# A two-layer streaming trunk on one core: a new order of GpSimd's transfers at the entry to attention, and query norm rows spread by TensorE

## The diff under test

GpSimd's list is reordered: group 3's key rows are no longer stored before the cached keys of group 0 are loaded, but after its values are loaded; the turned keys of group 0 are loaded before group 3's value rows are stored; three waits on the count of chunks used space these out. The waits of ScalarE and VectorE for the key stores move (ScalarE's to its first high part of the outputs). In place of the trip of the norm rows through DRAM, TensorE multiplies each of the four rows (partitions 0, 32, 64, 96) by a matrix with ones in just these rows, each product in one row quarter of the array and with all 128 columns, into four PSUM banks, from which VectorE scales the queries. The events `A`, `B`, `b` take slots 3 and 4 (16 further for the next group) in place of 3, 4 and 5.

```diff
--- before.py
+++ after.py
@@ -1771,7 +1771,6 @@
         val_blk = sb("val_blk", [P, BLOCKS, P], F32, pf)
         rs2 = sb("rs2", [P, T], F32, pf)
         kr_dram = nc.dram_tensor("key_norm_scratch", (GROUPS, GRP, T), F32, kind="Internal").ap()
-        qr_dram = nc.dram_tensor("query_norm_scratch", (GROUPS, GRP, TQ), F32, kind="Internal").ap()
         kT_dram = nc.dram_tensor("kT_scratch", (GROUPS, P, GRP, T), F32, kind="Internal").ap()
 
         PAD7 = 368
@@ -1881,7 +1880,8 @@
                 wait(pool, k_final, g + 1)
                 settled(own, cell[:, :])
                 pool.dma_start(kT_dram[g.value], kb[:, :, :]).then_inc(kT_out, 16)
-                store_rows(pool, g, "k", key_blk, k_out)
+                if g.a < GROUPS - 1:
+                    store_rows(pool, g, "k", key_blk, k_out)
 
             pool.wait_ge(lf_taken, 1)
             for name, t0, t1, src in (("p", 0, P, lf_out[:, 0, :]), ("p", P, 256, lf_out[:, 1, :]),
@@ -2226,7 +2226,8 @@
         mxs, sms = sb("mxs", [P, 4], F32, p4), sb("sms", [P, 4], F32, p4)
         qf, q_sq = sb("qf", [P, GRP, TQ], F32, p4), sb("q_sq", [P, GRP, TQ], F32, p4)
         PT = sb("PT", [P, 512], F32, p4)
-        qn, qR = sb("qn", [P, 4, TQ], F32, p4), sb("qR", [P, GRP, TQ], F32, p4)
+        qn = sb("qn", [P, 4, TQ], F32, p4)
+        pick, pad_pick = sb("pick", [P, P], F32, p4), sb("pad_pick", [P, GRP * TQ - P], F32, p4)
         qT = sb("qT", [P, GRP, TQ], F32, p4)
         pad_q = sb("pad_q", [P, PAD_Q], F32, p4)
         PT2, PTs = sb("PT2", [P, GRP, BW], F32, p4), sb("PTs", [P, 4, P], F32, p4)
@@ -2241,10 +2242,10 @@
         pad_y = sb("pad_y", [P, 3 * D - KD * TQ], F32, p5)
         p5.close()
         (xb_hi_made, xb_lo_made, F_high, F_low, sel_made, kc_landed, kt_landed, v_landed,
-         q_norm, q_root, q_rows, q_final, max_ready, probs_ready, max_new, probs_new, zg_made, oz_hi_made,
+         q_norm, q_root, max_ready, probs_ready, max_new, probs_new, zg_made, oz_hi_made,
          oz_ready, use_ready, y_stored) = (sem("a_" + n) for n in (
              "xb_hi_made", "xb_lo_made", "F_high", "F_low", "sel_made", "kc_landed", "kt_landed",
-             "v_landed", "q_norm", "q_root", "q_rows", "q_final", "max_ready",
+             "v_landed", "q_norm", "q_root", "max_ready",
              "probs_ready", "max_new", "probs_new", "zg_made", "oz_hi_made", "oz_ready", "use_ready", "y_stored"))
         use_free = [sem(f"use_free{b}") for b in range(4)]
 
@@ -2253,11 +2254,11 @@
 
         ATTEND = {5: "X0 Y", 6: "E0 EY", 7: "N0 NY X1", 8: "T0 TY E1 z", 9: "OY O0 N1 X2", 10: "T1 E2", 11: "O1 N2 X3",
                   12: "T2 E3", 13: "O2 N3", 14: "T3", 15: "O3"}
-        QUERIES = {0: "q K0", 1: "r n K1", 2: "f", 3: "A s K2", 4: "B K3", 5: "b"}
-
-        ATTEND_1 = {**ATTEND, 5: "b X0 Y"}
-        BESIDE = {0: {**QUERIES, **ATTEND_1}, 1: {**QUERIES, **ATTEND_1, 16: "q", 17: "r n", 18: "f", 19: "A", 20: "B s", 22: "b"},
-                  2: {1: "K0 K1", 2: "K2 K3", **ATTEND, 16: "q", 17: "r n", 18: "f", 19: "A", 20: "B s", 22: "b"},
+        QUERIES = {0: "q K0", 1: "r n K1", 2: "f", 3: "B s K2", 4: "b K3"}
+
+        ATTEND_1 = ATTEND
+        BESIDE = {0: {**QUERIES, **ATTEND_1}, 1: {**QUERIES, **ATTEND_1, 16: "q", 17: "r n", 18: "f", 20: "B s", 21: "b"},
+                  2: {1: "K0 K1", 2: "K2 K3", **ATTEND, 16: "q", 17: "r n", 18: "f", 20: "B s", 21: "b"},
                   3: {1: "K0 K1", 2: "K2 K3", **{k - 1: e for k, e in ATTEND.items()}}}
         BESIDE[3][7], BESIDE[3][8] = "T0 TY E1", "z OY O0 N1 X2"
         PARTS_NEXT = {1: "H0 H1", 2: "H2 H3"}
@@ -2302,7 +2303,7 @@
         for *_, events in order:
             for g, e in events:
                 USE[g, e] = uses
-                uses += {"q": 1, "X": 1, "Y": 2, "T": 2 if e != "TY" else 1, "O": 1}.get(e[0], 0)
+                uses += {"q": 1, "B": 4, "X": 1, "Y": 2, "T": 2 if e != "TY" else 1, "O": 1}.get(e[0], 0)
 
         def use(g, e, k=0):
             return USE[g, e] + k
@@ -2365,13 +2366,16 @@
             pool.wait_ge(used, C_FOX)
             settled(own, cell[:, :])
             kc_load(0)
-            store_rows(pool, Count(GROUPS - 1), "v", val_blk, v_out)
             pool.wait_ge(kT_out, 16 * GROUPS)
             kt_load(0)
+            store_rows(pool, Count(GROUPS - 1), "v", val_blk, v_out)
             pool.wait_ge(fox_set, 2)
             pool.wait_ge(v_out, ROW_STORES * GROUPS)
-            pool.wait_ge(k_out, ROW_STORES * GROUPS)
+            pool.wait_ge(used, C_FOX + 11)
             v_load(0)
+            pool.wait_ge(used, C_FOX + 13)
+            store_rows(pool, Count(GROUPS - 1), "k", key_blk, k_out)
+            pool.wait_ge(used, C_FOX + 18)
             for g in range(1, GROUPS):
                 pool.wait_ge(blk_made, BLK_KC + GRP * g)
                 settled(own, cell[:, :])
@@ -2389,7 +2393,7 @@
         def fox_scalar(act):
             def take_q(g, n, j, tile):
                 if g and j == 3:
-                    act.wait_ge(q_final, g)
+                    freed(act, use(g - 1, "B", GRP - 1))
                 for m in range(2):
                     u = tile + m
                     wait(act, used, n + 1)
@@ -2400,16 +2404,6 @@
             def inverse_norms(g):
                 act.wait_ge(q_norm, 2 * g + 1)
                 act.activation(qn[:, 1, :], qn[:, 0, :], ACT.Sqrt).then_inc(q_root, 1)
-
-            def rows_out(g):
-                act.wait_ge(q_norm, 2 * g + 2)
-                act.dma_start(qr_dram[g], qn[0:P:32, 2, :]).then_inc(q_rows, 16)
-
-            def rows_back(g):
-                act.wait_ge(q_rows, 32 * g + 16)
-                if g:
-                    act.wait_ge(q_final, g)
-                act.dma_start(qR[:, :, :], qr_dram[g].unsqueeze(0).to_broadcast([P, GRP, TQ])).then_inc(q_rows, 16)
 
             def exps(g, x):
 
@@ -2459,16 +2453,14 @@
                 freed(act, use(g, f"O{m}"))
                 if m == 0 and 0 < g < LAST_G:
                     wait(act, used, LAST_OUT[g - 1] + 1)
+                if m == 0 and not g:
+                    act.wait_ge(k_out, ROW_STORES * GROUPS)
                 hi = oe_hi if g == LAST_G else oz_hi
                 act.activation(hi[:, m, :], zg[:, m, :], ACT.Copy).then_inc(oz_hi_made, 1)
 
             def event(g, e):
                 if e == "n":
                     inverse_norms(g)
-                elif e == "A":
-                    rows_out(g)
-                elif e == "B":
-                    rows_back(g)
                 elif e == "z":
                     silu_z(g)
                 elif e == "EY":
@@ -2495,7 +2487,6 @@
                         act.activation(F2[0:BH, :], F_row[:, :], ACT.Copy).then_inc(F_high, 1)
                     if j == 7:
 
-                        act.wait_ge(k_out, ROW_STORES * GROUPS)
                         act.wait_ge(kT_out, 16 * GROUPS)
                 if kind == "Q" and j in (3, 7):
                     take_q(g, n, j, tile)
@@ -2512,8 +2503,6 @@
 
             def q_terms(g):
                 written(dve, use(g, "q"))
-                if g:
-                    dve.wait_ge(q_rows, 32 * g)
                 u = use(g, "q")
                 dve.tensor_tensor(qn[:, 0, :], aux[u % 4][:, 0:TQ], rs2[:, META:T], ALU.mult).then_inc(use_free[u % 4], 1)
                 freed(dve, u)
@@ -2543,11 +2532,11 @@
 
             def q_scaled(g):
 
-                dve.wait_ge(q_rows, 32 * (g + 1))
                 for x in range(GRP):
-                    ins = dve.scalar_tensor_tensor(qT[:, x, :], qf[:, x, :], g_qk[:, 1, GRP * g + x:GRP * g + x + 1],
-                                                   qR[:, x, :], ALU.mult, ALU.mult)
-                ins.then_inc(q_final, 1)
+                    u = use(g, "B", x)
+                    written(dve, u)
+                    dve.scalar_tensor_tensor(qT[:, x, :], qf[:, x, :], g_qk[:, 1, GRP * g + x:GRP * g + x + 1],
+                                             aux[u % 4][:, 0:TQ], ALU.mult, ALU.mult).then_inc(use_free[u % 4], 1)
 
             def maxima(g, x):
                 u = use(g, f"X{x}")
@@ -2648,8 +2637,12 @@
                 dve.memset(F2[:, :].bitcast(F32), 0.0).then_inc(fox_set, 1)
 
             def set_rows():
+                dve.wait_ge(blk_made, BLK_V + 2 * GROUPS)
                 own.done(dve.memset(minus[:, :], 0.0))
+                own.done(dve.memset(pick[:, :], 0.0))
                 own.wait()
+                for r in range(0, P, 32):
+                    own.done(dve.memset(pick[r:r + 1, :], 1.0))
                 for buf in (Pf, Ps):
                     own.done(dve.memset(buf[:, :], 0.0))
                 own.done(dve.tensor_scalar(minus[0:BH, :], ident[0:BH, 0:BH], -1.0, None, ALU.mult))
@@ -2671,7 +2664,6 @@
                         set_rows()
                     if j == 7:
 
-                        dve.wait_ge(k_out, ROW_STORES * GROUPS)
                         dve.wait_ge(kT_out, 16 * GROUPS)
                     if j == 2:
```

(13 more changed lines are left out.)

## The program it belongs to

```python
def shared_kv(x, kv_norm_g, w_kvf, b_f, k_norm_g):
    kvf = rmsnorm(x, kv_norm_g) @ w_kvf
    k = rmsnorm(kvf[..., :B_WIDTH].reshape(bsz, seq, B_HEADS, B_HEAD_DIM), k_norm_g)
    v = kvf[..., B_WIDTH:2 * B_WIDTH].reshape(bsz, seq, B_HEADS, B_HEAD_DIM)
...
def fox_attend(q, f_q, q_pos, k, v, f_k, k_pos):
    s = jnp.einsum('bqhd,bkhd->bhqk', q, k).astype(jnp.float32) * (B_HEAD_DIM ** -0.5)
    s = s + jnp.transpose(f_q, (0, 2, 1))[..., :, None] - jnp.transpose(f_k, (0, 2, 1))[..., None, :]
    s = jnp.where(k_pos[None, :] <= q_pos[:, None], s, -jnp.inf)
    p = jax.nn.softmax(s, axis=-1)
    return jnp.einsum('bhqk,bkhd->bqhd', p.astype(v.dtype), v)

def fox_layer(x, q_pos, f_q, k, v, f_k, k_pos, norm_g, w_in, q_norm_g, w_out, blocked):
    q, z = jnp.split(rmsnorm(x, norm_g) @ w_in, 2, axis=-1)
    q = rmsnorm(q.reshape(bsz, seq, B_HEADS, B_HEAD_DIM), q_norm_g)
    ...
    y = (o * jax.nn.silu(z)) @ w_out
    return x + y.astype(x.dtype), ...
```

## Where the time went without the edit

| What | Value |
|---|---|
| median of three executions | 1637.42 us |
| the profiled execution, its own time | 1638.0 us |
| its span in the profile | 1635.9 us |
| TensorE (PE) busy | 1599.6 us, 98% |
| VectorE (DVE) busy | 1116.4 us, 68% |
| ScalarE (ACT) busy | 742.1 us, 45% |
| GpSimd (POOL) busy | 424.6 us, 26% |
| chain that ended last, PE's share | 89% |
| mean granted TensorE clock | 0.996 |
| DMA | 309.56 MB, mean 189 GB/s |

### One profiled run, no edit

One profiled execution on the slowest core, in us unless ns is written; L12 is line 12 of the kernel. 1 busy time (PEld: TensorE's weight loads), 2 busy tenths in 40 slices (PEclk: granted clock), 3 DMA queues, 4 the chain that ended last, 5 costly groups with the idle time before them and its releaser, 6 DMA issues.

```text
span 1635.9 us, 28953 instructions
## 1 busy us (share of the span) xinstructions
PE 1599.6 (98%) x11383; PEld 1526.1 (93%) x11383; DVE 1116.4 (68%) x2100; ACT 742.1 (45%) x1238; POOL 424.6 (26%) x794
## 2 busy tenths in 40 slices
PE   8999999999999999999999999999999699999998
PEld 6999999999989999999999989999999599999997
DVE  5976666766677867768687798776545546564766
ACT  5555344443454453535445445454333254445342
POOL 1200111011234232331312216064367502020004
PEclk9999999999999999999999999999999899999999
DMA  7576677666876675666756556476568847574635
GB/s 195 168 194 168 184 196 201 164 181 184 233 214 216 197 245 179 208 204 204 239 183 225 188 180 177 131 214 205 183 201 217 212 153 180 169 208 149 193 106 121
DMA packets 317622, 309.56 MB, mean 189 GB/s; under 512 B 78920, under 2 KB 296128, under 8 KB 317488
## 3 DMA queue, kind: packets, MB, share of 16 engines
q1 hardware_dynamic: 274400, 223.02, 47.1%
q0 software_dynamic: 32352, 77.92, 15.3%
q10 hardware_dynamic: 10736, 6.78, 1.4%
HBM read 263.30 MB, written 44.34 MB: 188 GB/s over the span
## 4 chain that ended last, share of the span: by engine, by line
PE 89%; DVE 5%; DMA 2%; POOL 1%; ACT 1%; issue 1%; SPq 0%; DVEq 0%; ACTq 0%; POOLq 0%
PE acc L178 25%; PE acc L180 24%; PE acc L179 24%; PE aux L1516 3%; PE aux L1363 2%; PE aux L1489 2%; DVE w_lo L158 1%; PE aux L2717 1%; DMA qR<-query_norm_scratch 1%; PE aux L1342 1%; PE aux L1523 1%; POOL Kc L2349 1%; POOL out_p_k L1842 1%; PE aux L1535 1%; ACT w_hi L153 1%
## 5 line engine op out<-in xcount | busy, mean ns | idle before, releaser
L158 DVE TENSOR_TENSOR w_lo<-raw,w_hi 128x1024 fp32r<-128x1024 f32 x400 | 484.7, 1218 | 210.7 <-ACT w_hi L153 209.0
L153 ACT ACTIVATE w_hi<-raw 128x1024 fp32r<-128x1024 f32 x400 | 416.6, 1058 | 273.7 <-PE acc L180 248.0
L178 PE MATMUL acc<-xg_hi,w_hi 128*128 128x304 f32 x1536 | 470.6, 306 | 2.8 <-DVE w_lo L158 2.7
L180 PE MATMUL acc<-xg_hi,w_lo 128*128 128x304 f32 x1536 | 464.2, 302 | 0.0
L179 PE MATMUL acc<-xg_lo,w_hi 128*128 128x304 f32 x1536 | 462.9, 301 | 0.0
L105 POOL TENSOR_TENSOR cell<-cell 1x1 f32<-1x1 f32 x138 | 64.0, 463 | 976.6 <-DVE xc_lo L904 318.8
L178 PEld LDWEIGHTS acc<-xg_hi,w_hi 128*128 128x128 f32 x1536 | 289.6, 189 | 8.8 <-issue 6.3
L179 PEld LDWEIGHTS acc<-xg_lo,w_hi 128*128 128x128 f32 x1536 | 290.4, 189 | 0.8
L180 PEld LDWEIGHTS acc<-xg_hi,w_lo 128*128 128x128 f32 x1536 | 289.8, 189 | 0.0
L178 PE MATMUL acc<-xb_hi,w_hi 128*128 128x288 f32 x512 | 155.6, 304 | 5.3 <-DVE w_lo L158 5.3
L178 PE MATMUL acc<-hz_hi,w_hi 128*128 128x304 f32 x512 | 155.1, 303 | 0.4 <-DVE zs L988 0.4
(11 more groups left out here) (473 smaller groups left out, 2978.7 us busy)
## 6 DMA issues: line engine op xcount, KB each, us to landing
raw<-in_a_w_in SPq DMA_DIRECT2D x128, 512.0 KB, 4.0
raw<-in_a_w_out SPq DMA_DIRECT2D x64, 512.0 KB, 4.2
raw<-in_w_kvf SPq DMA_DIRECT2D x64, 512.0 KB, 4.4
raw<-in_b_w_in SPq DMA_DIRECT2D x64, 512.0 KB, 4.6
raw<-in_b_w_out SPq DMA_DIRECT2D x32, 512.0 KB, 3.7
raw<-in_a_wq SPq DMA_DIRECT2D x16, 512.0 KB, 4.1
raw<-in_a_wk SPq DMA_DIRECT2D x16, 512.0 KB, 4.1
raw<-in_a_wv SPq DMA_DIRECT2D x16, 512.0 KB, 5.3
```

The costliest lines, as they stand in the source:

```text
L153: act.activation(w_hi[:, s, :, :], raw[:, s, :, :], ACT.Copy).then_inc(hi_made, 1)
L158: dve.tensor_tensor(w_lo[:, s, :, :], raw[:, s, :, :], w_hi[:, s, :, :].bitcast(F32), ALU.subtract).then_inc(lo_made, 1)
L178: pe.matmul(acc[b][:, 0:width], wh, x_hi[:, k0 + k, :], start=st, stop=False)
L180: mm = pe.matmul(acc[b][:, 0:width], wl, x_hi[:, k0 + k, :], start=False, stop=last and k == 3)
```

## Expected

TensorE was taken to bound the kernel, except at the entry to attention. Terms of -18.4 us, plus 2.4 to 7.7, less about 1 of new waits, took 1637.4 to 1620 to 1628 us; point 1623.5, range 1618.5 to 1630.

## Timing with the edit

New time over old: 0.991, so faster.

| | before | after |
|---|---|---|
| median, first comparison (four runs each) | 1637.35 us | 1621.81 us (1621.03 to 1622.59) |
| ratio, 95% interval | | 0.991 [0.9894, 0.9925] |
| median, second comparison, on another chip | 1635.6 us | 1622.1 us |
| ratio, 95% interval | | 0.9922 [0.9907, 0.9937] |
| span of the profiled execution | 1635.9 us | 1619.6 us |

By the medians the change makes the kernel 15.5 us faster in the first comparison and 13.5 us in the second, or 0.8 to 0.9% by the ratios. A ratio is worked out from runs of both kernels on one chip and is not exactly that of the two medians.

What follows compares the result with a forecast made beforehand.

Steps and rivals of the forecast that it cites:

- The waits vanish: Entry to attention: TensorE's 5.3 us for low parts and 8.9 us for scaled queries go, -14.2 us; group 1's 1.2 us too.
- the allowance of 1 us for small new waits: Whole kernel: about 1 us set aside in the sum for new small waits.
- The cached keys: GpSimd, group 0: they issue from about 1237.5 to 1248 us and land some 8 us before VectorE wants them.
- the step that failed: Entry to attention: norm rows go to DRAM in 2.46 us and come back in 9.11 us, behind the value stores.
- The clock: Two slices with granted clock 0.88 and 0.61: 6.64 x 0.39 + 3.46 x 0.12 = 3.0 us given back.
- The added products: TensorE, four 288-column products per group: 0.6 us a group if row quarters overlap, 1.9 if not; +2.4 to +7.7 us.
- The norms in time: VectorE's inverse norms, 4.3 us, should end some 2 us before TensorE reaches the spread.
- The sum: Whole kernel: -18.4 plus 2.4 to 7.7, less about 1 us of new small waits; 1637.4 becomes 1620 to 1628 us.
- The other side: Group 1: second batch of cached keys lands late, stalls about 14 us, products do not overlap: 1641 us; chance slower 0.03.

## Afterwards

### Why the prediction was right, and where a step was not

The forecast was 1623.5 us (1618.5 to 1630) with faster at 0.94. Measured were 1621.8 and, on another chip, 1622.1 us.

**The main cause.** TensorE ran dry at the entry to the attention layer, first because VectorE sat waiting for cached keys that GpSimd had issued behind group 3's key rows, then because the norm rows went to DRAM and back before the queries could be scaled. Now it hardly does: its waits there fell from 14.2 to 1.4 us, and those after it from 3.5 to 0.9 us, 15.4 us less in all. The granted clock, which had read 0.88 and 0.61 in the two slices around the longest wait, stays at 1.00 there, which gives back another 2.2 us; the four new spreads cost 2.8. Each half alone leaves one long wait in place. With GpSimd's new order alone the kernel took 1632.2 us (ratio 0.9975) and TensorE still waited 8.0 us for scaled queries. With the spread alone it took 1628.9 us (0.9964), and TensorE waited 4.1 us for norms that were late behind the cached keys.

**The waits vanish.** This was the largest term, 14.2 us and another 1.2 in group 1. Right but for 1.4 us, which the allowance of 1 us for small new waits nearly held: one weight chunk's load stood on the chain for 14.02 us, and TensorE waited 1.4 us for the low part of it. All four kernels with the cached keys and the value stores moved forward have such a load on the chain (13.6 to 14.3 us).

**The cached keys.** They were forecast to issue from 1237.5 to 1248 us and did from 1236.8 to 1247.1; 8 us to spare was right too, for at most 8.0 us to landing puts the last by 1255, and VectorE wants the first at 1263.15.

**Why the trip through DRAM was long: the step that failed.** The prediction said that the rows came back in 9.11 us because they stood behind the value stores. In the trace it was worked out from, these stores had landed by 1281.2 us, and the way back began at 1282.27; what was under way during it was the load of group 0's values (issued from 1281.75, landing 9.7 to 12.8 us later) and, from 1285.56, the cached keys of group 1. With the new order and the trip kept, the value stores were issued 11 us before the trip, the load of the values at its start and group 3's key rows from 4.2 us into it, and the rows took 7.40 us out and 5.73 back. With that load and the key rows held until the trip was over, the trip took 6.3 us, TensorE's wait was 1.3 us in place of 8.0 and the kernel took 1623.8 us (ratio 0.9931). So it was moving that load which shortened the trip, at least for a part: without it in the way the rows' store takes 1.63 us, and it had been under way for 4.2 us when the first key row was issued. The shares of the key rows, and of group 1's cached keys in the kernel before, are not separated.

The forecast did not suffer, since the change takes the whole trip away. But the step matters for what the spread is worth. Beside that load it is the reason for most of the gain; against a trip with nothing in its way it wins 1.7 us: on one chip the four runs with the trip took 1623.4 to 1624.4 us, the four with the spread 1621.5 to 1623.2. The traces give 4.1 us fewer waits (6.6 against 2.5) less 2.8 us of products, 1.3 us. The Trainium skill, "DMA: Bandwidth & Descriptors", section "Issuing engines are not separate DMA queues", says that DMAs started by ScalarE, SyncE or GpSimd run on the same 16 DMA engines and interleave. This case's trace agrees: ScalarE's store of four rows took 7.40 us while GpSimd's and the weights' transfers kept the DMA share at 0.98, and 1.63 us at a share of 0.11.

**The clock.** 3.0 us were forecast, from the busy time in two slow slices, each times what the slice's mean clock lacked. The term was right in kind and 0.8 us too large: the same products took 4.89 us before and 2.73 after, 2.2 us less. In the first of the two slices the 3.46 us of work ran at full speed, one product each 0.13 us, and the clock fell only in the idle time behind them. A mean over a slice with idle time in it does not say how fast the work in it ran. With the values' load behind the trip, where TensorE came to these products out of a wait of 1.3 us, they took 2.80 us, so coming out of a wait costs 0.07 us of this and the fallen clock the rest.

**The added products.** 2.4 to 7.7 us were allowed, by whether the row quarters overlap. They do: 0.70 us for four, 2.8 us for four groups. With all 128 rows in place of a quarter the four took 1.73 us and the kernel 4.6 us more of span. The Trainium skill, "TensorEngine Tiling (Array Packing)", section "Key Properties", says that different tiles can load weights and multiply in parallel; the two numbers agree.

**The norms in time.** VectorE was to end them 2 us before TensorE came to the spread. It ended at about 1272.5 us and TensorE came at 1272.98: some 0.4 us. The step held, with less room than said, because VectorE makes the low part of the next chunk before it begins (1267.13 to 1268.28 us), having waited for ScalarE.

**The sum.** New small waits make the time longer, so the forecast's own terms (18.4 us less, 2.4 to 7.7 more for products, 1 more for new waits) give 1622.4 to 1627.7 us and not 1620 to 1628. Measured is 0.6 us under that. The products came out near their cheapest, the clock gave 0.8 us less than forecast, and 1.4 us fewer waits for low parts after 1300 us (2.3 became 0.9, and the same with the spread alone) stood in no term. So part of the nearness of the point is that small errors cancelled.

**The other side.** The second batch of cached keys, now behind the key rows, was named as the way to a slower kernel. It went out at 1298.39 us, 12.8 us later than before, and nothing waited for it.

### What to carry to other kernels

Where a small transfer stands in a chain of waits, look at what the other queues have in flight in those microseconds before you replace it: here, beside GpSimd's new order, holding one 1.6 MB load (and the row stores behind it) back by three chunks took the ratio from 0.9975 to 0.9931, against 0.991 to 0.992 with the new data path. Undo the halves of a change one at a time and read the waits of each run, not only the times: here they saved 4.7 and 10.6 us of waits, and together 15.4. When a wait keeps TensorE idle for long, count the clock too, and from the products themselves: those right after it took 2.00 us in place of 1.08, and that loss went away only when neither long wait was left.

### What the runs showed of the hardware that was not expected

- Four rows, 4.5 KB, took 7.40 us to DRAM while the DMA share was 0.98, and 1.63 us at a share of 0.11. The length of the way back in another group of the same kernel (4.46 us in group 1) did not tell that of group 0 (9.11 us), where a bulk load runs beside it.
- With the spread alone the granted clock read 0.86 and 0.80 in the two slices around TensorE's idle times of 2.1 and 4.1 us, and the four quarter products right after them took 1.34 us, against 0.70 us in the kernel after.
- The granted clock fell while TensorE was idle: 0.93 and then 0.50 in two windows inside the 8.9 us of its wait. After waits of at most 1.5 us, in the kernel with the values' load held back, it read 1.00 in every slice of 10 us from 1250 to 1310.
- With the cached keys and value stores moved forward by 16 us the weights' stream paid: 14.02 us of the chain went to the load of a 512 KB chunk, and the seven chunks issued from 1236 to 1260 us took 11.5 us to land in the median, 5.2 in the kernel before. One took 15.7 us there too, but not on the chain. TensorE felt 1.4 us of it.
